# Gated linear attention outputs placed behind the next scores, PSUM banks given out anew, norm one unit later

## What was changed

The outputs of piece x - 9 are issued behind unit x, after the scores of piece x - 7 and ahead of the turned keys, which become a function of their own (`turn_gla`). Within the outputs the state's 64-row products come first, then the 128-row products of the masked scores. Outputs go to banks 5 and 6, state products to banks 3 and 4, beside the scores. `keep_k_end` also waits for the state update of the piece before. `keep_o` of the last piece, the squares, the sums of squares and the root each come one place later.

```diff
--- before.py
+++ after.py
@@ -918,6 +918,8 @@
 
             def keep_k_end(v):
                 act.wait_ge(gla_am, v + 1)
+                if v:
+                    act.wait_ge(gla_s, v)
                 nc.scalar.activation(k_end_t[:, v % 2, :], ps[:, 3, P:2 * P], ACT.Copy).then_inc(gla_ket, 1)
 
             def keep_o(v):
@@ -928,7 +930,7 @@
                 if v == 4:
                     act.wait_ge(cmp_x_ready, 4)
                 nc.scalar.activation(o_gla[:, 2 * b_:2 * b_ + 2, t * P:(t + 1) * P],
-                                     ps[:, 3:5, 3 * P:4 * P], ACT.Copy).then_inc(gla_oe, 1)
+                                     ps[:, 5:7, 0:P], ACT.Copy).then_inc(gla_oe, 1)
 
             def cmp_exp(w):
                 act.wait_ge(cmp_less, w + 1)
@@ -945,11 +947,16 @@
                 nc.scalar.activation(gn_sum[:, :], ps[:, 7, :], ACT.Copy).then_inc(cmp_copied, 1)
 
             def ahead_of(x):
-                if 9 <= x < 17:
-                    keep_o(x - 9)
+                if 10 <= x < 18:
+                    keep_o(x - 10)
                 if x == 16:
                     cmp_copy(1)
                 if x == 17:
+                    act.wait_ge(gla_oe, 8)
+                    for hd in range(GLA_HEADS):
+                        o = nc.scalar.activation(gn_square[:, hd, :], o_gla[:, hd, :], ACT.Square)
+                    o.then_inc(gn_sq, 1)
+                if x == 18:
                     act.wait_ge(gn_mm, 1)
                     nc.scalar.activation(gn_sum[:, :], ps[:, 4, :], ACT.Sqrt, scale=4.0 / P,
                                          bias=small[:, 21:22]).then_inc(gn_ms, 1)
@@ -982,10 +989,6 @@
                 if x == 15:
                     cmp_exp(0)
                 if x == 16:
-                    act.wait_ge(gla_oe, 8)
-                    for hd in range(GLA_HEADS):
-                        o = nc.scalar.activation(gn_square[:, hd, :], o_gla[:, hd, :], ACT.Square)
-                    o.then_inc(gn_sq, 1)
                     cmp_exp(1)
                 if x == 17:
                     cmp_keep(0)
@@ -1513,7 +1516,7 @@
                     n = 2 * t + c
                     chain.link(nc.vector.scalar_tensor_tensor(
                         state[:, b_, n + 1, :], state[:, b_, n, :], chunk_decay[:, b_, n:n + 1],
-                        ps[:, 5 + c, 0:P], ALU.mult, ALU.add))
+                        ps[:, 3 + c, 2 * P:3 * P], ALU.mult, ALU.add))
                 dve.sem_inc(gla_s, 1)
 
             def cmp_max(w):
@@ -2361,11 +2364,13 @@
                 pe.wait_ge(gla_ops, 2)
                 if v:
                     pe.wait_ge(gla_ket, v)
-                if v >= 2:
-                    pe.wait_ge(gla_oe, v - 1)
                 for j in range(2):
                     r = slice(j * HD, (j + 1) * HD)
                     nc.tensor.matmul(ps[:, 3 + j, 0:P], e_t[r, 2 + b_, toks], e_t[r, b_, toks], start=True, stop=True)
+
+            def turn_gla(v):
+                b_, t = divmod(v, 4)
+                toks = slice(t * P, (t + 1) * P)
                 nc.tensor.transpose(ps[:, 3, P:2 * P], k_end[:, b_, toks], ident[:, :]).then_inc(gla_a, 1)
 
             def ds_gla(v):
@@ -2381,7 +2386,7 @@
                     r = slice(c * CH, (c + 1) * CH)
                     for j in range(2):
                         hd = 2 * b_ + j
-                        o = nc.tensor.matmul(ps[j * HD:(j + 1) * HD, 5 + c, 0:P],
+                        o = nc.tensor.matmul(ps[j * HD:(j + 1) * HD, 3 + c, 2 * P:3 * P],
                                              k_end_t[r, v % 2, j * HD:(j + 1) * HD], g_v[r, t, hd * P:(hd + 1) * P],
                                              start=True, stop=True)
                 o.then_inc(gla_ds, 1)
@@ -2390,23 +2395,21 @@
                 b_, t = divmod(v, 4)
                 pe.wait_ge(gla_am, v + 1)
                 pe.wait_ge(gla_s, v + 1)
-                pe.wait_ge(gla_ket, min(v + 2, 8))
                 if v:
                     pe.wait_ge(gla_oe, v)
-                for j in range(2):
-                    hd = 2 * b_ + j
-                    nc.tensor.matmul(ps[:, 3 + j, 3 * P:4 * P], g_v[:, t, hd * P:(hd + 1) * P], am[:, v % 2, j, :],
-                                     start=True, stop=False)
                 for c in range(2):
                     for j in range(2):
                         r = slice(j * HD, (j + 1) * HD)
-                        o = nc.tensor.matmul(ps[:, 3 + j, 3 * P + c * CH:3 * P + (c + 1) * CH], state[r, b_, 2 * t + c, :],
-                                             e_t[r, b_, t * P + c * CH:t * P + (c + 1) * CH], start=False, stop=(c == 1))
+                        nc.tensor.matmul(ps[:, 5 + j, c * CH:(c + 1) * CH], state[r, b_, 2 * t + c, :],
+                                         e_t[r, b_, t * P + c * CH:t * P + (c + 1) * CH], start=(c == 0), stop=False)
+                for j in range(2):
+                    hd = 2 * b_ + j
+                    o = nc.tensor.matmul(ps[:, 5 + j, 0:P], g_v[:, t, hd * P:(hd + 1) * P], am[:, v % 2, j, :],
+                                         start=False, stop=True)
                 o.then_inc(gla_o, 1)
 
             def gn_sums():
                 pe.wait_ge(gn_sq, 1)
-                pe.wait_ge(gla_ket, 8)
                 for hd in range(GLA_HEADS):
                     o = nc.tensor.matmul(ps[32 * hd:32 * hd + 32, 4, :], ones[:, 0:32], gn_square[:, hd, :], start=True, stop=True)
                 o.then_inc(gn_mm, 1)
@@ -2419,14 +2422,10 @@
                                      start=True, stop=True).then_inc(gn_spread, 1)
 
             def in_the_middle(x):
-                if 9 <= x < 17:
-                    o_gla_of(x - 9)
                 if x == 15:
                     cmp_scores(0)
                 if x == 16:
                     cmp_products(1)
-                if x == 17:
-                    gn_sums()
                 if x == 19:
                     gn_spreads()
 
@@ -2438,6 +2437,12 @@
                     ds_gla(x - 8)
                 if 7 <= x < 15:
                     scores_gla(x - 7)
+                if 9 <= x < 17:
+                    o_gla_of(x - 9)
+                if 7 <= x < 15:
+                    turn_gla(x - 7)
+                if x == 17:
+                    gn_sums()
                 if 9 <= x < 13:
                     cmp_hidden(x - 9)
                 if x == 13:
```

## The program it belongs to

```python
q_t = qc * jnp.exp(b)
k_t = kc * jnp.exp(-b)
k_end = kc * jnp.exp(b_last - b)
a = jnp.where(causal, jnp.einsum('bhnid,bhnjd->bhnij', q_t, k_t), 0.0)
o_intra = jnp.einsum('bhnij,bhnjv->bhniv', a, vc)
ds = jnp.einsum('bhnjd,bhnjv->bhndv', k_end, vc)
...
def step(state, inp):
    dec, d = inp
    return dec[..., None] * state + d, state
...
o = o_intra + jnp.einsum('bhnid,bhndv->bhniv', q_t, s_prev)
...
o = o * lax.rsqrt(jnp.mean(o * o, axis=-1, keepdims=True) + NORM_EPS) * norm_g
```

## Baseline

| | before |
|---|---|
| median of 3 runs | 2040.8 us (2040.53 to 2041.79) |
| profiled execution, its own time | 2040.99 us |
| its span | 2039.3 us |
| mean granted TensorE clock | 0.998 |
| PE busy (matmuls) | 2011.6 us, 99% |
| PEld busy (weight loads) | 1699.8 us, 83% |
| DVE busy | 1017.8 us, 50% |
| ACT busy | 699.4 us, 34% |
| POOL busy | 349.1 us, 17% |
| PE's share of the chain that ended last | 93% |
| DVE's and ACT's share of that chain | 4%, 2% |
| longest wait of PE for another engine | 3.4 us |

### Its profile

How to read it: one execution, slowest core, us unless ns; L and a number is a source line. 1 busy time by engine, 2 the same in 40 slices (tenths; PEclk the granted TensorE clock), 3 DMA queues, 4 the chain that set the end, 5 groups by cost and what they waited for, 6 DMA issues and landing times.

```text
span 2039.3 us, 27624 instructions
## 1 busy us (share of the span) xinstructions
PE 2011.6 (99%) x11266; PEld 1699.8 (83%) x11266; DVE 1017.8 (50%) x1408; ACT 699.4 (34%) x1012; POOL 349.1 (17%) x207
## 2 busy tenths in 40 slices
PE   9999999999999999999999999999999999999998
PEld 7878888888888998889888887788887788888886
DVE  5358858438255435626735534642444554322335
ACT  6346743232124422315213212433443343212222
POOL 2000006858000001000585720000000200000000
PEclk9999999999999999999999999999999999999999
DMA  6221044544333233232453532222222232332231
GB/s 207 69 60 42 22 135 132 184 130 164 104 104 110 67 98 89 73 114 83 162 187 118 175 111 84 83 83 73 84 63 63 82 103 85 112 103 89 97 103 62
DMA packets 139131, 209.46 MB, mean 103 GB/s; under 512 B 5323, under 2 KB 114057, under 8 KB 139017
## 3 DMA queue, kind: packets, MB, share of 16 engines
q1 hardware_dynamic: 130048, 180.89, 27.4%
q0 software_dynamic: 6912, 25.17, 3.8%
q10 hardware_dynamic: 2056, 1.76, 0.3%
HBM read 205.70 MB, written 2.10 MB: 102 GB/s over the span
## 4 chain that ended last, share of the span: by engine, by line
PE 93%; DVE 4%; ACT 2%; POOL 1%; issue 1%; POOLq 0%; DVEq 0%; ACTq 0%
PE ps L2070 27%; PE ps L2072 27%; PE ps L2071 27%; PE ps L2125 1%; PE ps L2475 1%; PE ps L2486 1%; PE ps L2595 1%; PE ps L2692 1%; PE ps L2118 1%; PE ps L2117 1%; PE ps L2088 1%; POOL gate_t L688 1%; PE ps L2254 0%; PE ps L2464 0%; PE ps L2707 0%
## 5 line engine op out<-in xcount | busy, mean ns | idle before, releaser
L1332 DVE TENSOR_TENSOR w_lo<-w_raw,w_hi 128x2048 fp32r<-128x2048 f32 x150 | 347.8, 2319 | 560.2 <-ACT w_hi L701 560.1
L2070 PE MATMUL ps<-x_hi,w_hi 128*128 128x512 f32 x1248 | 492.4, 395 | 0.8 <-ACT v_sw L898 0.8
L2072 PE MATMUL ps<-x_hi,w_lo 128*128 128x512 f32 x1248 | 486.1, 389 | 0.0
L2071 PE MATMUL ps<-x_lo,w_hi 128*128 128x512 f32 x1248 | 486.0, 389 | 0.0
L701 ACT ACTIVATE w_hi<-w_raw 128x2048 fp32r<-128x2048 f32 x152 | 290.7, 1913 | 499.8 <-PE ps L2072 394.5
L2070 PEld LDWEIGHTS ps<-x_hi,w_hi 128*128 128x128 f32 x1248 | 234.8, 188 | 51.5 <-issue 5.0
L2072 PEld LDWEIGHTS ps<-x_hi,w_lo 128*128 128x128 f32 x1248 | 234.3, 188 | 49.5
L2071 PEld LDWEIGHTS ps<-x_lo,w_hi 128*128 128x128 f32 x1248 | 234.5, 188 | 46.4 <-issue 0.2
L2070 PE MATMUL ps<-w_hi,h_hi 128*128 128x512 f32 x688 | 267.9, 389 | 2.1 <-DVE g_row L1734 2.1
L2072 PE MATMUL ps<-w_hi,h_lo 128*128 128x512 f32 x688 | 267.7, 389 | 0.0
L2071 PE MATMUL ps<-w_lo,h_hi 128*128 128x512 f32 x688 | 267.7, 389 | 0.0
(11 more groups left out here) (383 smaller groups left out, 2748.7 us busy)
## 6 DMA issues: line engine op xcount, KB each, us to landing
w_raw<-in_ffn_w SPq DMA_DIRECT2D x64, 1024.0 KB, 5.4
ada_w<-in_w_ada POOLq DMA_DIRECT2D x48, 512.0 KB, 4.2
w_raw<-in_w_ffn_in SPq DMA_DIRECT2D x22, 1024.0 KB, 5.1
w_raw<-in_w_in SPq DMA_DIRECT2D x20, 1024.0 KB, 5.3
w_raw<-in_o_w_in SPq DMA_DIRECT2D x16, 1024.0 KB, 5.7
w_raw<-in_w_ffn_out SPq DMA_DIRECT2D x11, 1024.0 KB, 4.9
w_raw<-in_e_w_in SPq DMA_DIRECT2D x9, 1024.0 KB, 5.1
w_raw<-in_o_w_out SPq DMA_DIRECT2D x8, 1024.0 KB, 4.8
```

Of the source, the lines that this page charges most:

```text
L1332: nc.vector.tensor_tensor(w_lo[:, slot, :], w_raw[:, slot, :], w_hi[:, slot, :].bitcast(F32), ALU.subtract).then_inc(w_lo_ready, 1)
L2070: nc.tensor.matmul(dst, a_hi, b_hi, start=start, stop=False)
L2071: nc.tensor.matmul(dst, a_hi, b_lo, start=False, stop=False)
L2072: return nc.tensor.matmul(dst, a_lo, b_hi, start=False, stop=stop_)
```

## Expected

The prediction took TensorE, busy 99% of the span, to set the time. Unit 18 starting 2.8 us later, less 1.6 us saved on form switches, gave +1.2 us, about 2042.0 us, range 2039.8 to 2044.8 us.

## Timing with the edit

Run time stayed within half a per cent, up by 0.17%.

The changed kernel took 2044.59 us in the median (12 runs), the kernel before 2041.42 us (12 runs): 3.2 us more, ratio 1.0017 with a 95% interval of 1.001 to 1.0025. It is slower, by a little less than 0.2%. The forecast was 1.2 us slower.

What follows compares the result with a forecast made beforehand.

Steps and rivals of the forecast that it cites:

- The direction and the wait: First layer's GLA stage: 1.2 us slower in sum; TensorE stands about 5 us before the norm's sums, waiting for the squares.
- a clock that falls in the 5 us pause: TensorE's pause before the norm's sums: a possible clock fall, held only by the range's top, 2044.8 us.
- The saving: GLA outputs right behind the scores in 64-row form: two switches of 0.1 us fewer in eight units, 1.6 us.
- The chain behind the norm: Behind unit 18: root, reciprocal and keys' low parts come some 5 us later, just ahead of their readers, adding nothing.
- The way to the faster side: GLA units: each gives back 0.5 us, 4.0 - 2.8 makes it faster, 2039.6 us; faster by over 0.2%: chance 0.03.

## Review

### Why the prediction was right in kind and too small in size

- **The direction and the wait were right.** The forecast was 1.2 us slower: the squares, moved behind an exponential which waits for VectorE, hold up the sums of squares, and this outweighs what the outputs' new place saves. The exponential started at 145.93 us, 9.1 us behind the taking-in of unit 16 at 136.82 us, as forecast, and TensorE stood for 5.32 us; about 5 us were forecast. The 2044.59 us measured lie just inside the forecast range of 2039.8 to 2044.8 us. With the squares put back ahead of that exponential, and all else as changed, the kernel took 2039.16 us, ratio 0.9988 (0.9979 to 0.9997): faster than before.
- **The main cause of the slowdown** is this order on ScalarE: TensorE waits 5.32 us in place of 2.07 us before, and the slow clock which this pause brings costs 2.15 us. Together that is 5.4 us more, against a gain of 2.05 us in the pieces and about 0.3 us around the sums' old place. The stage grew by 3.04 us, the kernel by 3.2 us.
- **What failed: the clock was left out of the sum.** The prediction priced the pause at its own length: it let the sums and the turned probabilities take 1.1 + 0.6 us behind the squares and unit 18 its old time, and put "a clock that falls in the 5 us pause" into the top of its range only. It fell, to 0.50, and stayed there until 4.7 us behind the pause. At that clock the sums and the turned probabilities took 2.63 us together instead of 1.39 us, and unit 18 took 6.74 us instead of 5.83 us. With the pause filled by 20 matmuls whose results are overwritten, the clock stayed at 1.00 and the stage was 2.09 us shorter, at a ratio of 1.0005 (0.9995 to 1.0015). Without the clock term the forecast was good: that filled kernel's stage is 0.95 us longer than before, against the 1.2 us forecast. 1.2 us and 2.1 us make 3.3 us, the 3.2 us measured within the noise.
- **The evidence for the clock was there.** The prediction held that the kernel before, whose longest TensorE wait is 3.4 us, doesn't test a falling clock. That 3.4 us wait stands ahead of the program's first matmul and the longest between matmuls is 2.1 us, so nothing showed that 5 us are harmless. And the trace of the kernel before has a clock of 0.50 at 1326 us, behind waits of only 1.42 us and 0.54 us. The likeliest case should have held the clock term.
- **The saving was a little too small, and not for eight pieces.** Forecast: 0.2 us for each of eight, 1.6 us, from the 0.11 us by which one interval is longer. Measured: 2.05 us, 0.35 us for a piece, and that only where scores stand ahead of the outputs, in six of the eight pieces (6 x 0.35 = 2.1 us). The slower interval behind a switch shows only part of its price. With the 128-row products put back ahead of the 64-row ones at the new place, a piece took 2.20 us instead of 1.85 us and the gain was gone (unit 17 at 79.91 us behind the first scores instead of 77.96 us, and 80.00 us before). By the Trainium skill (TensorEngine Tiling (Array Packing), "Key Properties") a change of the tiling mode drains the array. The runs agree that a change costs time, 0.35 us for a way in and out here; the drain itself is not seen in them.
- **The chain behind the norm was right.** Root, reciprocal and the keys' low parts came 4 to 5 us later and nothing waited for them anew: the first product behind unit 19 still waited 0.78 us for ScalarE, as before.
- **A small misreading, without effect.** The prediction had unit 18 of the kernel before start at 149.97 us. Its first product started at 149.73 us; 149.97 us is where the turned probabilities ahead of it end. Read from starts throughout (151.0 + 1.00 + 0.39 us), unit 18 comes 2.7 us later instead of 2.8 us.
- **The way to the faster side did not happen.** It needed 0.5 us of gain in each of eight pieces, 4.0 us. The gain was 2.05 us; what makes the kernel faster is not a dearer switch but the squares' place.

### What to carry to other kernels

When work moves behind another instruction of an in-order queue, look at what that instruction waits for, not at how long it runs: here a 0.63 us exponential held ready squares back for 6.67 us. Where such a wait makes TensorE stand longer than any pause between matmuls that the trace already has at full clock, add the clock's price to the likeliest case, and look through the whole trace for stretches at the lower clock first. If the pause can't be moved, matmuls without a use in it can be cheaper than none: 20 of them gave 2.09 us back here. Group small products by their array form, and price a switch from the whole group's length in both orders rather than from the one interval behind it (0.35 us against 0.11 us here).

### What was not expected of the hardware

- The granted clock falls inside a pause and outlasts it. After a pause of 5.32 us it was 0.50 for another 4.7 us of busy array (2.15 us lost), after one of 5.99 us for 5.2 us (2.42 us lost); with the longest gap cut to 0.81 us it didn't fall. How much is lost varies with the length of the slow tail; what sets that length no run here shows.
- The length of one wait doesn't settle whether the clock falls. It fell behind a single wait of 3.63 us near the start of one execution. Behind waits of 1.42 us and 0.54 us around transposes it fell in the profiled execution of the kernel before (0.50 at 1326 us; eight transposes and 16 products took 4.39 us) and not in that of the changed kernel, with the same instructions (2.84 us).
- The same instructions of a piece cost 1.85 us or 2.20 us by their order alone.
- The start of the program, which no kernel here changes, moved the first scores between 60.25 and 65.21 us in the profiled executions. For differences of 0.1 to 0.3% a stretch measured within each trace told the kernels apart better than the medians did.
